# Expert weights of a two-layer diffusion block: two items to a transfer, into pairs of raw slots

### What is the reference?

```python
D_MODEL = 1024; SEQ = 256; N_EXPERTS = 8; TOP_K = 2
D_FF = ((8 * D_MODEL // 3 + 127) // 128) * 128     # 2816
EXPERT_FF = D_FF // 2                              # 1408

def _swiglu(t, w_gate_up, w_down):
    gu = t @ w_gate_up
    f = w_down.shape[0]
    return (jax.nn.silu(gu[..., :f]) * gu[..., f:]) @ w_down

def _moe(t, router_w, router_b, w_gate_up, w_down):
    logits = (t @ router_w).astype(jnp.float32) + router_b.astype(jnp.float32)
    top_v, top_i = lax.top_k(logits, TOP_K)
    gates = jax.nn.softmax(top_v, axis=-1)
    combine = jnp.sum(jax.nn.one_hot(top_i, N_EXPERTS, dtype=jnp.float32) * gates[..., None], axis=-2)
    y = jnp.zeros_like(t)
    for e in range(N_EXPERTS):
        y = y + combine[:, e:e + 1].astype(t.dtype) * _swiglu(t, w_gate_up[e], w_down[e])
    return y
```

### Which lines change?

One transfer now fills two neighbouring raw slots with two items. It waits until both items that had these slots have been subtracted, and it counts up one semaphore for the pair, on which the casts of both items wait. A partition's row in the transfer is 12288 bytes (2 x 1536 elements) or 8192 bytes (2 x 1024). Items 2k and 2k + 1 always have the same size. Buffers, casts, subtractions and matmuls stay as they are.

```diff
-        m_full = [sem(f"moe_full{i}") for i in range(M_SLOTS)]
+        m_full = [sem(f"moe_full{i}") for i in range(M_SLOTS // 2)]
...
             with sp.Fori(0, NEXP) as e:
-                for s, item in enumerate(M_ITEMS):
-                    slot, size = s % M_SLOTS, moe_size(item)
-                    sp.wait_ge(mo["w_lo"], e * MI + (s + 1))
-                    load(m_raw[:, slot, 0:size], moe_w[e, :, M_OFFSETS[s]:M_OFFSETS[s] + size], m_full[slot])
+                for s in range(0, MI, 2):
+                    slot, size = s % M_SLOTS, moe_size(M_ITEMS[s])
+                    sp.wait_ge(mo["w_lo"], e * MI + (s + 2))
+                    load(m_raw[:, slot:slot + 2, 0:size],
+                         moe_w[e, :, M_OFFSETS[s]:M_OFFSETS[s] + 2 * size].rearrange("p (s n) -> p s n", s=2),
+                         m_full[slot // 2])
...
             def m_split(e, s):

                 slot, size = s % M_SLOTS, moe_size(M_ITEMS[s % MI])
-                act.wait_ge(m_full[slot], e * M_FULL + 16 * (s // M_SLOTS + 1))
+                act.wait_ge(m_full[slot // 2], e * M_FULL + 16 * (s // M_SLOTS + 1))
                 act.wait_ge(mo["pe"], e * MI + (s + 1))
                 act.copy(m_hi[:, slot, 0:size], m_raw[:, slot, 0:size]).then_inc(mo["w_hi"], 1)
```

### Where does the old version spend its time?

The page is one execution under the profiler, slowest core; times in us unless marked ns, Lnnn a source line. Parts: engine busy times, 40 slices in busy tenths (PEclk is TensorE's granted clock), DMA queues, the critical chain, the costliest instruction groups (busy, mean ns, idle before and its releaser), DMA issues.

```text
span 1597.0 us, 21892 instructions
## 1 busy us (share of the span) xinstructions
PE 1428.5 (89%) x7973; PEld 1192.4 (75%) x7974; DVE 864.8 (54%) x1204; ACT 699.0 (44%) x1084; POOL 171.1 (11%) x145
## 2 busy tenths in 40 slices
PE   6759999988999999999758897779999999999986
PEld 3537778765788878888456666779898988898875
DVE  1456766635333242333535455337778887887443
ACT  3235656523321122121334444237666676676331
POOL 0002222200321312122002221000000000000000
PEclk8889999999999999999878888859999999999997
DMA  9043433452322243222013436218898998989430
GB/s 366 7 158 106 133 115 124 152 165 53 103 82 87 62 131 105 80 76 96 0 53 106 132 106 211 80 45 307 274 325 300 325 322 305 313 306 322 132 121 28
DMA packets 119673, 252.06 MB, mean 158 GB/s; under 512 B 7968, under 2 KB 81952, under 8 KB 118560
## 3 DMA queue, kind: packets, MB, share of 16 engines
q1 hardware_dynamic: 119584, 250.81, 47.2%
HBM read 249.74 MB, written 1.05 MB: 157 GB/s over the span
## 4 chain that ended last, share of the span: by engine, by line
PE 65%; DVE 16%; DMA 8%; ACT 6%; issue 4%; SPq 0%; POOL 0%; DVEq 0%; ACTq 0%; POOLq 0%
PE bank L1560 63%; DMA m_raw<-in_moe 6%; DVE m_lo L1467 4%; ACT m_hi L973 2%; DVE sq L1081 2%; DMA first_w<-in_ada 1%; DVE h_lo L1074 1%; DMA ada_raw<-in_ada 1%; DVE rstd L1058 1%; DVE pl_lo L1165 1%; PE bank L1869 1%; DVE w_lo L1053 1%; PE bank L1678 1%; DVE h_lo L1174 1%; DVE mw_lo L1179 1%
## 5 line engine op out<-in xcount | busy, mean ns | idle before, releaser
L1467 DVE TENSOR_TENSOR m_lo<-m_raw,m_hi 128x1536 fp32r<-128x1536 f32 (+1 forms) x192 | 309.4, 1621 | 101.7 <-ACT m_hi L973 100.2
L973 ACT CAST m_hi<-m_raw 128x1536 fp32r<-128x1536 f32 (+1 forms) x192 | 263.0, 1374 | 146.6 <-DMA m_raw<-in_moe 83.2
L1560 PE MATMUL bank<-h_hi,w_hi 128*128 128x512 f32 (+2 forms) x544 | 215.3, 396 | 47.5 <-DVE h_lo L1074 30.0
L1560 PE MATMUL bank<-h_hi,w_lo 128*128 128x512 f32 (+2 forms) x544 | 213.0, 392 | 0.0
L1560 PE MATMUL bank<-h_lo,w_hi 128*128 128x512 f32 (+2 forms) x544 | 212.3, 390 | 0.0
L1560 PEld LDWEIGHTS bank<-h_hi,w_hi 128*128 128x128 f32 (+1 forms) x544 | 105.0, 193 | 82.5 <-issue 46.3
L1560 PE MATMUL bank<-m_hi,xg_hi 128*128 128x384 f32 (+1 forms) x448 | 149.4, 334 | 8.9 <-issue 4.9
L1560 PE MATMUL bank<-m_lo,xg_hi 128*128 128x384 f32 (+1 forms) x448 | 146.3, 327 | 0.0
L1560 PE MATMUL bank<-m_hi,xg_lo 128*128 128x384 f32 (+1 forms) x448 | 146.3, 327 | 0.0
L1053 DVE TENSOR_TENSOR w_lo<-raw,w_hi 128x2048 fp32r<-128x2048 f32 (+4 forms) x49 | 112.4, 2303 | 59.8 <-ACT w_hi L823 33.4
L1560 PEld LDWEIGHTS bank<-h_lo,w_hi 128*128 128x128 f32 (+1 forms) x544 | 105.4, 194 | 22.5 <-issue 0.2
(11 more groups left out here) (274 smaller groups left out, 2931.7 us busy)
## 6 DMA issues: line engine op xcount, KB each, us to landing
m_raw<-in_moe SPq DMA_DIRECT2D x144, 768.0 KB, 5.9
ada_raw<-in_ada SPq DMA_DIRECT2D x80, 512.0 KB, 4.7
m_raw<-in_moe SPq DMA_DIRECT2D x48, 512.0 KB, 4.4
raw<-in_ffn_w_gate_up SPq DMA_DIRECT2D x44, 512.0 KB, 5.0
first_w<-in_ada SPq DMA_DIRECT2D x8, 1024.0 KB, 15.3
mw_raw<-in_mla SPq DMA_DIRECT2D x8, 640.0 KB, 7.8
raw<-in_ffn_w_down SPq DMA_DIRECT2D x8, 576.0 KB, 4.6
raw<-in_ffn_w_down SPq DMA_DIRECT2D x12, 384.0 KB, 3.6
```

What stands on the lines that cost most here:

```text
L973: act.copy(m_hi[:, slot, 0:size], m_raw[:, slot, 0:size]).then_inc(mo["w_hi"], 1)
L1467: dve.tensor_tensor(m_lo[:, slot, 0:cut], m_raw[:, slot, 0:cut], m_hi[:, slot, 0:cut].bitcast(f32), ALU.subtract).then_inc(mo["w_lo"], 1)
L1560: return pe.matmul(out_, lhs, rhs, start=start, stop=stop, skip_group_check=True)
```

### How long did it take before?

| | |
|---|---|
| time, median of 3 | 1602.68 us (1602.36 to 1605.05) |
| the profiled execution: its time, its span | 1599.15 us, 1597.0 us |
| TensorE matmul busy | 1428.5 us, 89% |
| VectorE busy | 864.8 us, 54% |
| ScalarE busy | 699.0 us, 44% |
| DMA queue that loads all tensors | 250.81 MB, 47.2% of 16 engines' span |
| item loads (m_raw) | 144 of 768 KB, 48 of 512 KB |

### What did the forecast say?

TensorE and DMA engines, both nearly full, bound the narrow experts; with two loads in the ring the queue runs dry. 10.5 us more per expert, 73 over seven, less 2: 1602.7 + 71 = 1674 us, range 1642 to 1700.

### Faster or slower?

The kernel now needs 4.5% more time.

| | before | after |
|---|---|---|
| time, median | 1603.87 us (4 runs) | 1676.78 us (1675.25 to 1680.37, 4 runs) |
| ratio of after to before | | 1.0454, 95% interval 1.0426 to 1.0481 |
| span of the profiled execution | 1597.0 us | 1675.6 us |

The change made the kernel 4.5% slower, 72.9 us by the medians; the two profiled spans differ by 78.6 us. (Beside the changed kernel the one before had a median of 1603.87 us.)

A forecast was written before the change was run, and what follows sets the result against it.

The forecast's parts named there:

- What bounds the stage: Expert stage, seven narrow one-block experts of eight: TensorE busy 48.4 of 50 us, DMA share 0.90, raw ring turning in 9.5 us.
- Two added waits: Raw ring: a load starts only when both items are split, the first cast when both landed; 10.5 us more per expert.
- Landing of a pair: Raw ring loads: 4.3 + 768 x 0.7/256 = 6.4 us for a large pair, about 5.0 us for small items.
- Other work inside the loop: Narrow experts: other work on ScalarE and VectorE inside the loop adds 1 to 2 us, giving 66 to 67 us.
- The sum: Whole kernel: 10.5 us more per narrow expert, 73 us over seven, less 2 us: 1602.7 + 71 = 1674 us.
- the ends of the stage: Expert stage: 2 us taken off; the last, wide expert is paced by TensorE and hides the longer loop.
- The strongest other side: Raw ring: 12288-byte rows land a pair in 4.5 us or less, loop 9.5 us, time 1600 us; faster 0.03, same 0.03.

### Why was the prediction right, and which terms were off?

The forecast was 1674 us, range 1642 to 1700, slower with a chance of 0.94. The kernel took 1676.78 us, 1.0454 of the one before (1.0426 to 1.0481).

**The main cause.** Loading the items in pairs left a ring of only two loads, and a pair's slots are held through a landing (5.9 us, the median for 1536 KB), two casts and two subtractions before they are asked for again. The DMA engines run dry in that time: their share fell from 0.91 to 0.69 in the narrow experts, 314 to 258 GB/s, and TensorE's idle time rose from 8.7 to 45.1 us in 300. Six narrow experts took 66.6 us each instead of 55.8. With a third pair in the ring, and transfers and waits otherwise as in the change, the kernel took 1591.25 us, 0.9915 of the kernel before; this shows that it was the depth of the ring. (Six slots loaded singly took 1581.48 us, so pairs may still cost some 10 us at that depth.) The form of the transfer was not the cause: with two transfers of 768 KB and both waits kept it took 1689.34 us.

**What bounds the stage: right for TensorE and the ring.** The prediction took the narrow experts as nearly balanced between TensorE and the DMA engines, with the turn of the raw ring on top. Before, TensorE was busy for 291.3 of 300 us there, so that a longer turn could only add time. The forecast also held the DMA engines to be nearly full; they were not yet a limit, as with six slots loaded singly they moved 330 GB/s at a share of 0.92 and TensorE was busy for all of 300 us.

**Two added waits: right, and now split.** The load that waits for both slots, put into the kernel before alone, gave 1.0213 (1.013 to 1.0296); the cast that waits for both items, alone, gave 1.0337 (1.029 to 1.0383). Both with two transfers gave 1.053 (1.048 to 1.058): within these intervals they add. The prediction priced only their sum.

**Landing of a pair: 6.4 us forecast, 5.9 measured (median; the mean is 6.1); small pairs 5.0 against 4.8.** This term was too large, by the means 4.5 x 0.3 + 1.5 x 0.2 = 1.7 us an expert, which has 4.5 turns with large items and 1.5 with small. It had been extended from undisturbed loads of 512 KB (3.6 us) and 768 KB (4.3 us) by their difference of 0.7 us for 256 KB; their medians are rounded and came from 6 and 7 loads, and the slope was too steep. The measured pairs, 4.8 us for 1024 KB and 5.9 for 1536 KB, give 1.1 us for 512 KB. Undisturbed pairs, in the wide expert, took 4.9 and 5.9 us.

The Trainium skill (DMA: Bandwidth & Descriptors, "Anatomy of one DMA") has a fixed cost of about 2.0 us and 436 GB/s beyond it, for transfers issued from GpSimd; by it an estimate for 1536 KB is 5.6 us and for 1024 KB 4.4. The trace, whose loads were issued from SyncE, lies 0.3 and 0.4 us above that.

**Other work inside the loop: 1 to 2 us an expert forecast, about 4 measured.** In the narrow experts 12 pairs are loaded in 66.6 us, 11.1 us for a turn of two pairs. An expert's landings are 4.5 x 6.1 + 1.5 x 4.8 = 34.7 us of it (means), its casts and subtractions 4.5 x 5.0 + 1.5 x 3.5 = 27.8, which leaves 4.1 us. One turn shows what that is: from the landing at 1353.7 us to the next issue at 1360.2 us it took 6.5 us, where 5.0 were casts and subtractions, and an activation (0.5 us), a product (0.53 us) and a part of the put-back stood between them. Some 0.2 us a turn, from the freeing subtraction to the start of the load, belong to it too; the loop of the kernel before had such gaps as well, 9.7 us from one load to the next (1335.19 to 1344.92 us) where the forecast added up 9.5. This term was too small by roughly what the landing and the other terms were too large. That the two cancelled was luck, and so the expert came out at 66.6 us against 66 to 67 forecast.

**The sum: a slip, and luck at the end.** 66 to 67 us less the 55.3 that an expert took before is 10.7 to 11.7 us, and the forecast went on with 10.5 and 73 us for seven experts. By its own terms it should have had 75 to 82. Measured were 10.8 us for each of six and 12.2 for the first, 77.1 in all. The 2 us taken off for the ends of the stage were not found either: the wide expert took 107.3 us instead of 105.7. So the profiled runs lie 78.7 us apart against 71 forecast, and only the medians, 72.9 us apart, come near to it. The size of the hit, 3 us, is luck in part; the mechanism is not.

**The strongest other side: part of it was true.** It said that long rows would move faster and with less fixed time, so that the loop shrinks to what it was. One merged transfer instead of two back to back did gain, 1676.78 against 1689.34 us with both waits in place. It saves one issue in the loop: the second load started 0.67 us after the freeing subtraction, the merged one 0.14 us. On average the whole pair landed 6.6 us after it with two transfers and 6.3 with one, so the gain is 0.3 us a turn, and the loop was still far from the one of before. Longer rows gave little: in the trace a packet of 6144 bytes took a median of 234 ns, so 468 for two, and one of 12288 bytes 460. The Trainium skill (DMA: Bandwidth & Descriptors, "Measured") advises transfers of 1 MiB and more for three quarters of the peak rate. The measurement here goes the other way, and it decides: the step from 768 KB to 1536 KB took the rate from 314 down to 258 GB/s, as the buffer stayed the same size and so held half as many loads; with a third pair it was 325.

**The clock** played a small part: granted 1.00 of full speed (the level of 2.4 GHz) before and a mean of 0.98 after in the stretch. That mean stands for about 12 of the 300 us at the lower level of 1.2 GHz. Had TensorE set the pace all through them, they would have cost 6 us by this estimate, where its idle time rose by 36.4 us; and ScalarE's waits for TensorE, by which a slower TensorE would lengthen the turn, fell from 13.1 to 3.9 us. What the lower level cost was not measured on its own.

### What carries over to other kernels?

When transfers are merged and the buffer is not enlarged, count the loads that remain under way: the slots are held from issue through landing to the last read of the pair, and what a turn fetches divided by its length is the rate that the ring allows (four items in 11.1 us here, against 9.3 before). Time the turn with everything that the splitting engines do between, not with the splits alone. To find out which it is, separate the late issue, the late use and the form of the transfer, each of which is a change of two or three lines, and try one more slot.

### What did the runs show of the hardware that was not expected?

A merged load of 1536 KB landed after a median of 5.9 us, where a single one of 768 KB had taken 6.0 in the full queue of before and 4.3 in the wide expert: by this comparison 1.7 of a single load's 6.0 us came from the other loads beside it. Of two loads issued back to back from one queue the last started about 0.5 us later than one of twice the size (0.67 against 0.14 us after the freeing instruction), but it landed only 0.3 us later on average; over the kernel that came to 12.6 us by the medians. And six raw slots with single loads left TensorE no idle time in 300 us at a DMA share of 0.92 and 330 GB/s, in 0.9861 (0.9832 to 0.989) of the time before: the DMA engines, at a share of 0.91 with four slots, were not yet what held the kernel.
